# The experts' down weights: sent for by GpSimd in place of SyncE

**Profiler page.** The page is one execution under the profiler, slowest core; times in us unless marked ns, Lnnn a source line. Parts: engine busy times, 40 slices in busy tenths (PEclk is TensorE's granted clock), DMA queues, the critical chain, the costliest instruction groups (busy, mean ns, idle before and its releaser), DMA issues.

```text
span 1487.7 us, 21432 instructions
## 1 busy us (share of the span) xinstructions
PE 1338.1 (90%) x8891; PEld 1042.7 (70%) x8891; DVE 750.5 (50%) x1455; ACT 468.1 (31%) x940; POOL 34.4 (2%) x57
## 2 busy tenths in 40 slices
PE   7999999999999986777799999999999998876577
PEld 6778888866888863444478878888678897544344
DVE  6787987668831320200239967774896224010002
ACT  3633577353101220210044336762620022100002
POOL 7000000000000000000010000000000000000000
PEclk9999999999999998899899999999999999988889
DMA  9644544432275389999955454544304826999994
GB/s 244 170 141 126 185 142 141 106 129 85 86 267 206 137 339 421 421 421 420 407 186 149 117 162 118 142 135 136 105 29 155 335 98 261 375 421 420 421 410 188
DMA packets 166312, 333.24 MB, mean 224 GB/s; under 512 B 38825, under 2 KB 125431, under 8 KB 142402
## 3 DMA queue, kind: packets, MB, share of 16 engines
q1 hardware_dynamic: 163490, 326.65, 61.2%
q0 software_dynamic: 2144, 4.59, 1.2%
q10 hardware_dynamic: 576, 0.57, 0.1%
HBM read 328.76 MB, written 4.06 MB: 224 GB/s over the span
## 4 chain that ended last, share of the span: by engine, by line
PE 66%; DMA 21%; DVE 9%; ACT 2%; issue 1%; SPq 0%; ACTq 0%; DVEq 0%
PE psum L1729 43%; DMA wide<-in_moe_w_up 19%; PE psum L2150 6%; PE psum L1796 2%; PE psum L2094 2%; PE psum L1956 1%; DMA both_dft<-in_moe_w_down 1%; PE psum L1819 1%; PE psum L1783 1%; PE psum L2025 1%; PE psum L2140 1%; PE psum L1993 1%; PE psum L2172 1%; PE psum L2179 1%; PE psum L1830 1%
## 5 line engine op out<-in xcount | busy, mean ns | idle before, releaser
L1729 PE MATMUL psum<-hT,ring 128*128 128x256 f32 x2464 | 542.2, 380 | 1.3 <-DVE hT L1184 1.3
L1729 PEld LDWEIGHTS psum<-hT,ring 128*128 128x128 f32 x2464 | 463.4, 189 | 76.6 <-issue 13.3
L2150 PE MATMUL psum<-wide,arena 128*32 128x256 f32 x1024 | 83.4, 496 | 86.4 <-DMA wide<-in_moe_w_up 86.4
L1618 DVE TENSOR_TENSOR arena<-arena,psum 128x256 f32<-128x256 f32 x16 | 9.8, 610 | 261.0 <-PE psum L2150 261.0
L2150 PEld LDWEIGHTS psum<-wide,arena 128*32 128x32 f32 x1024 | 39.1, 141 | 129.1 <-DMA wide<-in_moe_w_up 91.7
L1729 PE MATMUL psum<-wide,ring 128*128 128x256 f32 x512 | 113.2, 380 | 0.0
L703 ACT ACTIVATE arena<-psum 128x512 f32<-128x512 f32 (+2 forms) x76 | 41.2, 553 | 212.9 <-PE psum L1729 165.5
L1729 PEld LDWEIGHTS psum<-wide,ring 128*128 128x128 f32 x512 | 96.5, 190 | 14.2 <-issue 1.6
L976 ACT ACTIVATE arena<-psum 128x512 f32<-128x512 f32 x32 | 19.1, 597 | 255.6 <-PE psum L2140 255.6
L1310 DVE TENSOR_TENSOR_SCAN arena<-s_col,arena 128x256 f32<-128x256 f32 x128 | 81.0, 674 | 0.1
L1641 DVE COPY rope_t<-psum 128x512 f32<-128x512 f32 x16 | 11.1, 691 | 115.6 <-PE psum L2172 115.6
(11 more groups left out here) (375 smaller groups left out, 1904.9 us busy)
## 6 DMA issues: line engine op xcount, KB each, us to landing
ring<-in_w_in SPq DMA_DIRECT2D x64, 1024.0 KB, 5.8
wide<-in_moe_w_up SPq DMA_DIRECT2D x14, 4096.0 KB, 23.7
ring<-in_moe_w_down SPq DMA_DIRECT2D x48, 1024.0 KB, 18.3
gates<-in_moe_w_gate SPq DMA_DIRECT2D x44, 1024.0 KB, 23.5
arena<-in_moe_w_gate SPq DMA_DIRECT2D x10, 1024.0 KB, 23.5
hT<-in_moe_w_gate SPq DMA_DIRECT2D x10, 1024.0 KB, 25.7
ring<-in_s_w_glu SPq DMA_DIRECT2D x8, 1024.0 KB, 5.2
ring<-in_w_mix_out SPq DMA_DIRECT2D x8, 1024.0 KB, 5.2
```

What stands on the lines that cost most here:

```text
L1729: ins = pe.matmul(out, w[:, k, c0:c0 + m], rhs[:, k, :], start=k == 0, stop=k == nk - 1)
L2150: ins = pe.matmul(psum[rows, b, 0:FF], hg[:, k, rows], weights(e)[:, k * FF:(k + 1) * FF], start=k == 0, stop=k == KT - 1)
```

**Timings so far.**

- time, median of 3 (lowest, highest): 1490.78 us (1490.3, 1492.65)
- profiled execution: its time, its span: 1489.81 us, 1487.7 us
- TensorE busy, granted clock: 1338.1 us (90%), 0.962
- VectorE, ScalarE, GpSimd busy: 50%, 31%, 2%
- hardware queue of SyncE (q1): 326.65 MB, 61.2% of 16 engines
- software queue of GpSimd (q0): 4.59 MB, 1.2% of 16 engines
- chain that ended last: TensorE 66%, DMA 21%
- of it, TensorE's dense products (L1729), the up weights' DMA: 43%, 19%

**Task.**

```python
def hier_moe(h, w_group, b_group, w_expert, b_expert, w_gate, w_up, w_down):
    t = h.reshape(-1, d)                                   # 256 x 1024
    ...                                                    # routing gives combine: 256 x 32
    out = jnp.zeros_like(t)
    for g in range(N_GROUPS):
        sl = slice(g * EXP_PER_GROUP, (g + 1) * EXP_PER_GROUP)
        hid = jax.nn.silu(jnp.einsum('td,edf->tef', t, w_gate[sl])) * jnp.einsum('td,edf->tef', t, w_up[sl])
        out = out + jnp.einsum('tef,efd->td', hid * combine[:, sl, None], w_down[sl])
    return out.reshape(bsz, seqlen, d)
```

**Change tried.** The function `down` moves from SyncE's program into GpSimd's, and with it all its calls. GpSimd waits itself for the products that free the pages. The second half of the last quad's down weights, which stood behind both halves of the last up weights in SyncE's queue, is issued when the first half of the last up weights has landed: `up_loaded` rises by 16 for each quad of a layer, in the last quad by the first half alone. GpSimd's clearing of `b_blk` comes behind its last down issue. The gate and up weights stay with SyncE, without its waits on `moe_down`.

```diff
--- before.py
+++ after.py
@@ -577,12 +577,6 @@
                 sp.dma_start(up_page[:, :, rows, :], a["moe_w_up"][l][QUAD * q:QUAD * (q + 1)].rearrange("e (p k) c -> p e k c", p=P)[:, :, rows, :]).then_inc(
                     *(signal or up_loaded.rise()))
 
-            def down(l, q, experts=range(QUAD)):
-
-                for e in experts:
-                    sp.dma_start(down_page(q)[e], down_of(l, QUAD * q + e)).then_inc(down_loaded[l][q % 2], 16)
-
-
             sp.dma_start(ident[:], a["c_ident"]).then_inc(x_loaded, 16)
             sp.dma_start(view(arena, 0, TT, D), a["x"][0].rearrange("(k p) d -> p k d", p=P)).then_inc(x_loaded, 16)
             sp.dma_start(view(arena, 2048, TT, D), a["mem"][0].rearrange("(k p) d -> p k d", p=P)).then_inc(mem_loaded, 16)
@@ -615,12 +609,6 @@
                     if chunk == ("xa_kv", 3):
                         sp.wait_ge(*done(l, ("hy_out", 3)))
                         up(l, 0)
-                sp.wait_ge(*done(l, ("xa_v", 1)))
-                down(l, 0)
-                sp.wait_ge(*done(l, ("xa_o", 3)))
-                if l == 0:
-                    sp.wait_ge(saved, 6 * 16)
-                down(l, 1)
                 sp.wait_ge(*done(l, ("h_tok", 3)))
                 gate(l, 1, 0)
                 for q in range(1, QUADS):
@@ -632,19 +620,12 @@
                         for half, loaded in ((0, s5_b_loaded), (1, s5_c_loaded)):
                             cols = slice(1024 * half, 1024 * (half + 1))
                             sp.dma_start(s5_raw[l + 1][:, cols], kept[2][:, cols]).then_inc(loaded[l + 1], 16)
-                    if q == QUADS - 1:
-                        sp.wait_ge(*moe_down(l, q - 1))
-                        down(l, q, range(0, QUAD // 2))
                     sp.wait_ge(*moe_up(l, q))
                     if q == QUADS - 1:
                         up(l, q, slice(0, KT // 2))
                         up(l, q, slice(KT // 2, KT), (last_up_loaded[l], 16))
-                        down(l, q, range(QUAD // 2, QUAD))
                     else:
                         up(l, q)
-                    if q < QUADS - 2:
-                        sp.wait_ge(*moe_down(l, q))
-                        down(l, q + 1)
 
             for n in range(2):
                 cols = slice(512 * n, 512 * (n + 1))
@@ -655,6 +636,11 @@
 
         @block.gpsimd
         def _(g):
+
+            def down(l, q, experts=range(QUAD)):
+
+                for e in experts:
+                    g.dma_start(down_page(q)[e], down_of(l, QUAD * q + e)).then_inc(down_loaded[l][q % 2], 16)
 
             g.memset(route_all[:, KT * (GROUPS + EXPERTS):], 0.0).then_inc(route_cleared, 1)
             g.memset(par_rows, 0.0).then_inc(cleared, 1)
@@ -690,6 +676,20 @@
                     g.dma_start(kept[0], memT[:].rearrange("p k t -> p (k t)")).then_inc(saved, 16)
                     g.wait_ge(angle_step, 11)
                     g.dma_start(kept[1][:, 0:6 * P + TT * W], tables).then_inc(saved, 16)
+                g.wait_ge(*done(l, ("xa_v", 1)))
+                down(l, 0)
+                g.wait_ge(*done(l, ("xa_o", 3)))
+                if l == 0:
+                    g.wait_ge(saved, 6 * 16)
+                down(l, 1)
+                for q in range(2, QUADS - 1):
+                    g.wait_ge(*moe_down(l, q - 1))
+                    down(l, q)
+
+                g.wait_ge(*moe_down(l, QUADS - 2))
+                down(l, QUADS - 1, range(0, QUAD // 2))
+                g.wait_ge(up_loaded.sem, 16 * QUADS * (l + 1))
+                down(l, QUADS - 1, range(QUAD // 2, QUAD))
                 if l + 1 < DEPTH:
                     g.wait_ge(*moe_gate(l, QUADS))
                     g.memset(b_blk, 0.0).then_inc(b_cleared, 1)
```

**Estimate beforehand.** The prediction took the experts to be bound by their transfers, not their order. Its terms at the stage's ends summed to +6 us, less 1 us of slack: 1490.8 + 5 = 1496 us, range 1487 to 1510.

**After the run.** Slower: a run takes 0.72% more time than it did.

The changed kernel takes 1500.39 us (median of 4, 1498.63 to 1504.85), the kernel before 1490.54 us in the same comparison (median of 4). The ratio is 1.0072, with a 95% interval of 1.0058 to 1.0086: slower by 9.85 us. The ratio is formed from all executions; the two medians by themselves are 0.66% apart. The profiled execution after has a span of 1503.1 us, the longest of its four, so differences of single stages are read from the traces and the total from the medians.

A forecast was written before the change was run, and what follows sets the result against it.

The forecast's parts named there:

- Inside the stage I expect nothing: Middle of the experts' stage: down transfers beside gate or up transfers take from one what they give the other; 0 us.
- Its queue was never empty there: Inside the experts' stage: SyncE's waits for the down products fall away, but its queue always held work; no gain expected.
- The closing pair of down experts: End of each layer: last two down experts, sent late by GpSimd, land later; 4 us first layer, 1 us last.
- The start of each stage: Start of each experts' stage: the opening down page starts 0.5 to 1 us later from GpSimd.
- the software queue moves bytes as fast: Experts' stage: a third of the traffic moves to the software queue, no byte taken away, inside the stage 0 us.
- The rival, about 1486 us: Layer ends: early down weights leave last up halves alone in their queue, TensorE's closing waits shrink; faster, chance 0.14.

**Why the direction was right, by luck, and the size half.**

**The main cause: nothing was left to transfer behind the last up weights but one.** The 32 experts of a layer go in eight quads of four. In each layer, two of the last quad's down experts (2.1 MB) used to stand behind the up weights of the last quad but one in SyncE's queue and kept the DMA engines busy while TensorE multiplied them, which must end before the last up weights may be sent for. Sent for by GpSimd, they share the engines with those up weights and are done too soon. Counted from the start of the layer's attention output product, those up weights landed after 210.4 and 210.6 us before, in the first and the second layer, and after 215.3 and 216.4 us with the change; 2.1 MB are 5.0 us at 421 GB/s, in two layers 10 us. The engines then run short by 2.6 us of work in the first layer and 6.1 us in the second, against next to nothing and 1.0 us before, so the time isn't won back. Holding these two back until the up weights had landed, and nothing else, brought the kernel from 1500.39 to 1492.82 us (0.72% over the kernel before becomes 0.19%). Conversely the kernel before, with only these two put ahead of the up weights in its one hardware queue, took 1499.6 us, 0.67% more.

**"Inside the stage I expect nothing": this step failed.** The step said that a down transfer beside a gate or up transfer takes from one what it gives to the other, and that the order costs nothing. It priced the stage by windows in its middle, where the engines move about 420 GB/s before and after. It holds while something always waits in a queue. It doesn't at the last quad but one, where the next up weights can't be sent for yet and no further down page follows. The step put 0 us where the holes grew by 7.7 us. "Its queue was never empty there" was true of SyncE's queue before; the bytes that made it so were the ones that the change took out of it.

**The closing pair of down experts, sized at 4 us in the first layer and 1 us in the last: the first shows 0.5 to 2 us and the last nothing.** These two are what the prediction took its loss from. They are sent for late, as foreseen: 8.7 and 9.2 us after the last up weights in the first layer, where it had been 1.0 and 2.6 us. But from the issue of the last up weights to the start of the last down product the first layer took 23.0 us and before 22.5, and the second took 20.9 us in both. With that pair put back in SyncE's queue the kernel took 1499.5 us, 0.66% over the kernel before where the change as made was 0.72% over, a difference within their intervals; the stretch of the first layer took 21.0 us there, 2 us less than with the change, and the second again 20.9. The pair may still be the larger part of the 0.19% that is left with the other pair held back: there the stretch took 24.1 us in the first layer, 1.6 us more than before, and 20.9 in the second. With both put right, and the earlier down pages held back too, the kernel was at 1490.73 us, 1.0006 of before (0.9996 to 1.0016). Which of these two closes that gap wasn't tried by itself.

**The start of each stage, 0.5 to 1 us in each layer for an opening down page sent by GpSimd: no run shows it.** From the start of the attention output product to the gate product of the first quad the first layer took 32.5 us before and after. The second took 32.5 before and 33.6 after, but it also took 33.6 in a kernel in which SyncE sends for all down weights, and 32.5 in one in which GpSimd does. So that 1.1 us comes and goes whoever sends.

**That the software queue moves bytes as fast was right.** The 67.1 MB that changed queues took 49.8% of 1503.1 us less in the hardware queue than 61.2% of 1487.7, which is 162 us of all 16 engines, and 12.1% of 1503.1 less 1.2% of 1487.7 more in the software queue, 164 us; the shares are rounded to 0.1%, which is 1.5 us. The Trainium skill, "DMA: Bandwidth & Descriptors", section "Issuing engines are not separate DMA queues", says that transfers issued by different engines run on the same 16 DMA engines and interleave, and that a second issuing engine saves only the time of issue. The trace agrees: the rate stays at 421 GB/s. By that rule the change could win next to nothing. What it gave up was an order, and that is most of the 9.85 us.

**The rival, about 1486 us because the last up half arrives sooner and TensorE's closing waits shrink, didn't happen.** In the first layer TensorE's wait of 0.55 us for that half did go, but its closing wait for the down weights grew from 1.78 to 2.53 us. And the last up weights are themselves sent for 4.5 us late in the first layer and 6.8 us in the second, counted from the attention output product.

The sum was thus +5 us, from terms at the start and the end of the stage, where the measured +9.85 us came mostly from one that the sum had at zero. That the forecast had the right direction, and a range that holds the result, was luck: its reason for slower is worth 0.5 to 2 us in the traces.

**What to carry to other kernels.**

A single queue is also a schedule: whatever stands behind a critical transfer is the engines' work for the time in which its consumer holds the buffer. Before moving part of the traffic to another issuer, list at each point where the next critical transfer waits for a product what is left to transfer, in us at the full rate, and compare it with that product; the last rounds of a loop, where no further page follows, come first. If a second issuer is wanted, let it wait for the landing that its transfer used to stand behind: in this kernel that wait alone took back three quarters of the loss.

**What the runs showed of the hardware.**

- The software queue shares the 16 engines with the hardware queue without a loss that the shares in the profile can show: 162 us of engine time for 67.1 MB became 164 us. Each 1 MB of down weights took GpSimd 528 ns to issue, at the median.
- Two queues in flight take from each other: with the down pair beside them, the up weights of the second layer's seventh quad landed 23.68 us after issue; with it held back, 17.66 us. The Trainium skill, "DMA: Bandwidth & Descriptors", section "Queues, rings and completion order", says that each DMA engine takes turns between the queues that have work for it. The 6.0 us longer are 2.5 MB at 421 GB/s, against the pair's 2.1 MB, which bears this out in kind; the 0.4 MB over are not explained.
- The same up product took 5.36 us before and 6.38 us after, in the second layer's seventh quad. TensorE had sat idle before it for 7.8 us and 8.3 us, and the granted clock at the product's start was 0.50 (1.2 GHz) in both. In the kernel before it was 0.50 from 1440 to 1444 us and 0.87 in the next 4 us; in the changed kernel it was 0.50 from 1452 to 1460 us. The same product right behind a wait for transfers thus differed by 1.0 us, and the longer one kept the next up weights waiting by as much. The first layer shows that the change doesn't lengthen it as such: there it took 5.54 us before and 5.17 us after.
